# The factor of the second norm applied to the results of the fused projection instead of to its input

### Which function is being tuned?

```python
def rms_norm(x, g):
    y = x * lax.rsqrt(jnp.mean(x * x, axis=-1, keepdims=True) + NORM_EPS)
    return y * g
...
x = x + conv_mixer(rms_norm(x, norm_g[0]), ...)
h = rms_norm(x, norm_g[1])
u = h @ nsa_w_in            # 1024 -> q 1024, z 1024, kv 6 x 256, gate logits 48
q, z, kv, gl = jnp.split(u, ...)
o = g0 * compressed(q, kv[0:2]) + g1 * selected(q, kv[2:4]) + g2 * window(q, kv[4:6])
x = x + (o * silu(z)) @ nsa_w_out
y = rms_norm(x, final_norm_g)
```

### What does the change do?

`Hh` and `Hl` are split from x times the gain, with no `H2`; the factor rstd is kept as a row spread over the partitions (`RS`) and as a column (`rcol`), and is multiplied in where results leave PSUM. Queries and z now leave by VectorE (ScalarE applies Silu to z in SBUF). Tiles 0 and 1 take all products with `Hh` first, in the order `k_first` (features 4, 5, 0, 1, 2, 3, 6, 7), with the sums of squares between them, and then those with `Hl`. The PSUM pair of a feature tile is shifted by one, the last token weight's high words move to another address, and the low words of the third query tile's weights are made ahead of the wait for the compression. `keep_q(i)` writes `QT` from PSUM times a constant times `RS`, `scale_z(i)` writes `ZT` from PSUM times `RS`; each first waits for its tile.

```diff
-            sum_x(KT - 2)
-            sum_x(KT - 1)
-            pe.wait_ge(rstd_kept, 3)
-            spread(4, rstd4).then_inc(rstd_ready, 1)
...
-            for k in range(KT):
-                pe.wait_ge(hh_ready, k + 1)
-                pe.wait_ge(hl_ready, k + 1)
+            for i, k in enumerate(k_first):
+                pe.wait_ge(hh_ready, i + 1)
                 for n in range(2):
-                    mm = f_part(n, k, n, Hl)
+                    if i == 0:
+                        pe.wait_ge(x_added, 6 + n)
+                    for part, w in enumerate((ringEh[n][:, k, :], ringEl[:, n, k, :])):
+                        for dst, cols in halves(f_pair(n)):
+                            nc.tensor.matmul(dst, w, Hh[:, k, cols], start=(i == part == 0), stop=False)
+                if i in (3, 5):
+                    sum_x(KT - 2 if i == 3 else KT - 1)
+            for n in range(2):
+                for i, k in enumerate(k_first):
+                    pe.wait_ge(hl_ready, i + 1)
+                    for dst, cols in halves(f_pair(n)):
+                        mm = nc.tensor.matmul(dst, ringEh[n][:, k, :], Hl[:, k, cols], start=False, stop=(i == KT - 1))
+                mm.then_inc(f_done, 1)
+                if n == 0:
+                    pe.wait_ge(rstd_kept, 3)
+                    pe.wait_ge(x_added, KT)
+                    for j, bank in enumerate((6, 7, 0, 1)):
+                        mm = nc.tensor.matmul(ps[:, bank, 0:Q], ones[32 * j:32 * j + 1, :], rstd4[32 * j:32 * j + 1, :],
+                                              start=True, stop=True)
+                    mm.then_inc(rstd_ready, 1)
+            pe.wait_ge(rs_ready, 2)
+            for i in range(5):
+                mm = nc.tensor.matmul(ps[:, 0, i:i + 1], RS[0:1, first_of(i):first_of(i) + P], ones[0:1, 0:1],
+                                      start=True, stop=True)
...
+                nc.scalar.activation(Hh[:, k, :], X[:, k, :], ACT.Copy, scale=gains[:, 1, k:k + 1])
...
+            for b in range(2):
+                nc.scalar.activation(RS[:, 2 * Q * b:2 * Q * b + 2 * Q].rearrange("p (b q) -> p b q", b=2),
+                                     ps[:, 6 - 6 * b:8 - 6 * b, 0:Q], ACT.Copy).then_inc(rs_ready, 1)
...
-                nc.scalar.activation(split(QT[:, i, 0:NP_]), prompt_of(pair), ACT.Copy, scale=HD ** -0.5)
-                nc.scalar.activation(split(ZT[:, i, 0:NP_]), prompt_of(i % 2), ACT.Silu)
+                act.wait_ge(z_scaled, i + 1)
+                nc.scalar.activation(ZT[:, i, :], ZT[:, i, :], ACT.Silu).then_inc(zt_ready, 1)
...
-                normalized(H2[:, k, :], X[:, k, :], gains[:, 1, k:k + 1], ps[:, 4:8, 0:Q])
+                nc.vector.scalar_tensor_tensor(Hl[:, k, :], X[:, k, :], gains[:, 1, k:k + 1], Hh[:, k, :].bitcast(F32),
+                                               ALU.mult, ALU.subtract).then_inc(hl_ready, 1)
...
-                    nc.vector.tensor_copy(split(KTm[:, b, gp, 0:NP_]), prompt_of(n % 4))
+                    nc.vector.tensor_tensor(split(KTm[:, b, gp, 0:NP_]), prompt_of(pair), RSp, ALU.mult)
...
+            keep_q(0)
+            low_wE(FT_KV + 2)
+            keep_q(1)
             dve.wait_ge(comp_done, 1)
...
+            scale_z(FT_Z - 1)
             for r in (1, 0):
```

More of the change, by code:

```diff
@@ L195, in build @@
         assert s <= VSR
-        H2 = at("H2", [P, KT, T], G0 + KT * ROW)
         Hl = at("Hl", [P, KT, T], G0 + KT * ROW, F32R)
@@ L203, in build @@
         wtokh = at("wtokh", [P, KT - 1, VTOK], G0, F32R)
-        wtokh_last = at("wtokh_last", [P, VTOK], SMT, F32R)
+        wtokh_last = at("wtokh_last", [P, VTOK], 217728, F32R)
+        RS = at("RS", [P, T], SMT + 2 * P * 4)
         QT = at("QT", [P, 8, T], G0)
@@ L240, in build @@
         rsum = at("rsum", [P, 16], s); s += 64
-        gsc = at("gsc", [P, 16], s); s += 64
+        gsc = at("gsc", [P, 16], s)
+        rcol = at("rcol", [P, 5], s); s += 64
         m16 = at("m16", [P, HEADS], s); s += 64
@@ L339, in build @@
         wO_in = [sem(f"wO_in{i}") for i in range(KT)]
-        h2_ready = sem("h2_ready")
+        rs_ready = sem("rs_ready")
+        z_scaled = sem("z_scaled")
         hh_ready = sem("hh_ready")
@@ L381, in build @@
         kl1_last = sem("kl1_last")
-        steep_set = sem("steep_set")
+        tables_set = sem("tables_set")
         q_sharp = sem("q_sharp")
@@ L409, in build @@
         x2_added = sem("x2_added")
-        fold_set = sem("fold_set")
         rows_done = sem("rows_done")
@@ L415, in build, with f_pair, first_of @@
         y_ready = sem("y_ready")
+        k_first = (4, 5, 0, 1, 2, 3, 6, 7)
+        def f_pair(n):
+            return (n + 1) % 4
+        def first_of(i):
+            return min(i * P, T - P)
         def tok_bank(i):
-            return 2 * i if i < 4 else 2
+            return 2 * f_pair(i)
         def weights_at(u):
@@ L727, in _ @@
             pe.wait_ge(wEl_first, 2)
-            for k in range(KT):
-                pe.wait_ge(hh_ready, k + 1)
-                pe.wait_ge(hl_ready, k + 1)
+            for i, k in enumerate(k_first):
+                pe.wait_ge(hh_ready, i + 1)
                 for n in range(2):
-                    mm = f_part(n, k, n, Hl)
-                    if k == KT - 1:
-                        mm.then_inc(f_done, 1)
+                    if i == 0:
+                        pe.wait_ge(x_added, 6 + n)
+                    for part, w in enumerate((ringEh[n][:, k, :], ringEl[:, n, k, :])):
+                        for dst, cols in halves(f_pair(n)):
+                            nc.tensor.matmul(dst, w, Hh[:, k, cols], start=(i == part == 0),
+                                             stop=False)
+                if i in (3, 5):
[17 more added lines that the diff above has]
+                                      start=True, stop=True)
+            mm.then_inc(rstd_ready, 1)
             for n in range(2, FT_KV):
+                if n == 3:
+                    pe.wait_ge(rs_ready, 3)
                 if n >= 4:
                     pe.wait_ge(kv_kept, n - 3)
-                f_tile(n, n % 4)
+                f_tile(n, f_pair(n))
             pe.wait_ge(wTh_ready, KT)
@@ L745, in _ @@
                 else:
-                    pe.wait_ge(v_kept, 2)
-                first = min(i * P, T - P)
+                    pe.wait_ge(v_kept, 1)
+                first = first_of(i)
                 for k in range(KT):
@@ L798, in q_or_z @@
                     else:
-                        pe.wait_ge(zt_ready, i - 1)
+                        pe.wait_ge(z_scaled, i - 1)
                     if i == 0:
@@ L1032, in fold_rows @@
             def fold_rows():
-                pe.wait_ge(fold_set, 1)
+                pe.wait_ge(tables_set, 3)
                 pe.wait_ge(rows_kept, 1)
@@ L1198, in _, with high_h @@
                 high_wE(n)
+            def high_h(k):
+                nc.scalar.activation(Hh[:, k, :], X[:, k, :], ACT.Copy, scale=gains[:, 1, k:k + 1]).then_inc(hh_ready, 1)
             square_x(KT - 3)
+            for k in k_first[:2]:
+                high_h(k)
             square_x(KT - 2)
+            for k in k_first[2:7]:
+                high_h(k)
             square_x(KT - 1)
+            high_h(k_first[7])
             root(3)
-            for k in range(KT):
-                act.wait_ge(h2_ready, k + 1)
-                nc.scalar.activation(Hh[:, k, :], H2[:, k, :], ACT.Copy).then_inc(hh_ready, 1)
+            act.wait_ge(store_p, 16)
+            act.wait_ge(rstd_ready, 3)
+            for b in range(2):
+                nc.scalar.activation(RS[:, 2 * Q * b:2 * Q * b + 2 * Q].rearrange("p (b q) -> p b q", b=2),
+                                     ps[:, 6 - 6 * b:8 - 6 * b, 0:Q], ACT.Copy).then_inc(rs_ready, 1)
             act.wait_ge(wtok_in, 16)
-            act.wait_ge(store_p, 16)
             for k in range(KT):
@@ L1212, in _ @@
                 high_wE(k + 2)
+            act.wait_ge(rs_ready, 3)
             for i in range(5):
@@ L1216, in _ @@
                 nc.scalar.activation(V[0:rows.stop - rows.start, i, :].rearrange("p (b n) -> p b n", b=2),
-                                     ps[rows, tok_bank(i):tok_bank(i) + 2, 0:VH], ACT.Copy).then_inc(v_kept, 1)
+                                     ps[rows, tok_bank(i):tok_bank(i) + 2, 0:VH], ACT.Copy,
+                                     scale=rcol[rows, i:i + 1]).then_inc(v_kept, 1)
             act.wait_ge(v_kept, 5)
@@ L1234, in _ @@
                                      ACT.Silu, bias=pe_hid[:, kv:kv + 1]).then_inc(hid_ready, 1)
-            for i in range(FT_Q):
-                pair = 3 if i % 2 else 1
-                act.wait_ge(f_done, FT_KV + i + 1)
-                nc.scalar.activation(split(QT[:, i, 0:NP_]), prompt_of(pair), ACT.Copy, scale=HD ** -0.5)
-                nc.scalar.activation(QT[:, i, NP_:T], sample_of(pair), ACT.Copy, scale=HD ** -0.5).then_inc(q_kept, 1)
-                if i + 2 <= FT_Q:
-                    high_wE(FT_KV + i + 2)
```

(69 more changed lines are left out.)

### What did one profiled run look like?

How to read it: one execution, slowest core, us unless ns; L and a number is a source line. 1 busy time by engine, 2 the same in 40 slices (tenths; PEclk the granted TensorE clock), 3 DMA queues, 4 the chain that set the end, 5 groups by cost and what they waited for, 6 DMA issues and landing times.

```text
span 961.3 us, 19510 instructions
## 1 busy us (share of the span) xinstructions
PE 901.3 (94%) x7364; PEld 771.0 (80%) x7364; DVE 621.5 (65%) x1463; ACT 426.8 (44%) x835; POOL 382.7 (40%) x364
## 2 busy tenths in 40 slices
PE   4999999999999869999799999899989999999995
PEld 2999999999999629999799967899985666664574
DVE  4699999999999769321564041325368999974413
ACT  5545554555455277312322111224447888871102
POOL 2598888888788569001011000600045332200000
PEclk9999999999999988999899999999988999999998
DMA  9344543454354550324047301521228000315002
GB/s 373 112 112 126 170 144 110 128 174 137 110 134 130 182 193 1 133 98 171 1 176 182 83 1 40 215 88 63 66 79 284 2 1 2 110 46 219 1 1 93
DMA packets 43025, 107.86 MB, mean 112 GB/s; under 512 B 20675, under 2 KB 21731, under 8 KB 38531
## 3 DMA queue, kind: packets, MB, share of 16 engines
q1 hardware_dynamic: 42658, 106.20, 33.9%
q10 hardware_dynamic: 288, 0.54, 0.2%
HBM read 81.87 MB, written 12.17 MB: 98 GB/s over the span
## 4 chain that ended last, share of the span: by engine, by line
PE 86%; DVE 5%; POOL 3%; ACT 2%; issue 2%; DMA 0%; ACTq 0%; DVEq 0%
PE ps L601 57%; PE ps L997 6%; PE ps L902 4%; PE ps L881 3%; POOL C L1840 3%; PE ps L778 3%; PE ps L624 2%; PE ps L872 2%; PE ps L873 2%; DVE C L1424 1%; PE ps L842 1%; PE ps L570 1%; PE ps L895 1%; PE ps L774 1%; DVE S L1620 1%
## 5 line engine op out<-in xcount | busy, mean ns | idle before, releaser
L1367 DVE SCALAR_TENSOR_TENSOR ps<-VP,tapc,ps 128x512 f32<-128x512 f32 x245 | 184.6, 753 | 9.0 <-ACT ps L1124 4.0
L601 PE MATMUL ps<-Hh,ringAh 128*128 128x256 f32 (+1 forms) x768 | 161.0, 291 | 4.8 <-DVE Xl L1345 4.7
L601 PE MATMUL ps<-Hh,ringAl 128*128 128x256 f32 (+1 forms) x768 | 159.1, 288 | 0.0
L601 PE MATMUL ps<-Xl,ringAh 128*128 128x256 f32 (+1 forms) x768 | 157.9, 287 | 0.0
L1795 POOL TENSOR_TENSOR ringAl<-ringA,ringAh 128x1024 fp32r<-128x1024 f32 x48 | 114.8, 2408 | 58.2 <-ACT ringAh L1090 50.9
L601 PEld LDWEIGHTS ps<-Hh,ringAh 128*128 128x128 f32 x768 | 123.1, 189 | 17.8 <-issue 17.8
L601 PEld LDWEIGHTS ps<-Xl,ringAh 128*128 128x128 f32 x768 | 123.8, 189 | 0.0
L601 PEld LDWEIGHTS ps<-Hh,ringAl 128*128 128x128 f32 x768 | 122.9, 189 | 0.0
L601 PE MATMUL ps<-Hh,ringEh 128*128 128x256 f32 (+1 forms) x384 | 84.2, 302 | 7.1 <-DVE ringEl L1467 4.6
L601 PE MATMUL ps<-Hh,ringEl 128*128 128x256 f32 (+1 forms) x384 | 82.6, 298 | 0.0
L1090 ACT ACTIVATE ringAh<-ringA 128x1024 fp32r<-128x1024 f32 x48 | 50.6, 1061 | 61.0 <-PE ps L601 56.7
(11 more groups left out here) (255 smaller groups left out, 1918.7 us busy)
## 6 DMA issues: line engine op xcount, KB each, us to landing
ringA<-in_w_a SPq DMA_DIRECT2D x16, 1536.0 KB, 6.9
G<-VP SPq DMA_DIRECT2D x60, 256.0 KB, 4.8
ringE<-in_w_f SPq DMA_DIRECT2D x24, 512.0 KB, 3.6
ringC<-in_w_c SPq DMA_DIRECT2D x8, 1024.0 KB, 5.5
cache_cmp<-in_cache_cmp SPq DMA_DIRECT2D x32, 128.0 KB, 2.8
cache_sel<-in_cache_sel SPq DMA_DIRECT2D x16, 256.0 KB, 2.9
cache_win<-in_cache_win SPq DMA_DIRECT2D x1, 4096.0 KB, 14.5
out_win_s<-in_win_state SPq DMA_DIRECT2D x1, 4032.0 KB, 17.4
```

The costliest lines, as they stand in the source:

```text
L601: mm = nc.tensor.matmul(dst, w, x[:, cols], start=begins, stop=ends)
L1367: nc.vector.scalar_tensor_tensor(acc[:] if k == last else ps[:, 7], src, w, ps[:, 7], ALU.mult, ALU.add).then_inc(near_step, 1)
```

### How long did it take before?

| | |
|---|---|
| time, median of 3 runs | 964.8 us (963.51 to 965.4) |
| profiled execution's span | 961.3 us |
| PE busy | 901.3 us (94%) |
| DVE busy | 621.5 us (65%) |
| ACT busy | 426.8 us (44%) |
| POOL busy | 382.7 us (40%) |
| PE share of the chain that ended last | 86% |
| DVE share of that chain | 5% |
| stretch 465 to 473 us: PE busy, granted clock | 2.79 of 8 us, 0.83 |
| stretch 490 to 522 us: PE busy, granted clock | 32.00 of 32 us, 1.00 |
| stretch 590 to 610 us: PE busy, granted clock | 17.19 of 20 us, 1.00 |
| stretch 610 to 653 us: PE busy, granted clock | 43.00 of 43 us, 0.96 |

### What happened to the run time?

The edit saved 0.76% of the run time.

The changed kernel takes 955.95 us (median of 6 runs, 951.53 to 958.15) beside 963.85 us for the kernel before on the same chip: a ratio of 0.9924 with a 95% interval of 0.9900 to 0.9947, that is 5 to 10 us less. The profiled execution's span is 954.5 us, against 961.3.

What follows compares the result with a forecast made beforehand. TensorE was taken to bound the kernel, so its pauses and restart clock count. 964.8 - 7.0 (norm) - 3.6 (compression pause and clock) + 1.0 (late attention) = 955.2 us, range 951.0 to 959.5.

Steps and rivals of the forecast that it cites:

- The norm: From the last output product to projection tile 2: high-word products start without rstd, tile 2 starts at 481.3, gaining 7.0 us.
- the sums of squares, the spread and the column products: Between the 64 high-word products after the last output product: forecast to put about 1.8 us between them.
- The pause behind the compression: Before the third query tile: its weights' low words come earlier, gaining 2.8 us and perhaps 0.8 of clock.
- The clock term: Behind the compression's pause: perhaps 0.8 us of lost clock regained after it.
- The late start of the attention: End of z tiles: last scaling precedes 2.91 us of low keys; first score about 2.6 us later, about 1.0 left.
- The other side: Four softmax rounds: VectorE keeps TensorE waiting, 1.5 plus 1.7 us each, 13 us in all, near 968; slower 0.04.
- the forecast's two pauses: TensorE, norm to last z tile: works without a break except at the norm and behind the compression.

### Why was the prediction right, and where its sizes were off?

The main cause of the gain is that TensorE no longer stands still while the second norm's rstd is formed and spread: the products with the high words need only x and the gain, so they start 0.4 us behind the last output product. From the last output tile to tile 2 of the projection the kernel takes 29.9 us where it took 35.3. With the wait for rstd put back into the changed kernel, 3.8 of these 5.4 us were lost again, and the ratio to the kernel before went from 0.9924 to 0.9979, 5.3 us (the intervals leave room for 3.8). The other 1.6 us were not tried alone, but the traces hold them: in the kernel before TensorE waited 2.44 us more, behind the spread of rstd, for the words of the normalised input, and its 96 products took 0.8 us more at the lower clock than in the kernel with rstd put back; against that stand 1.3 us of products for rstd's column and a pause before tile 2 that is 0.3 us longer. So the earlier split of tile 2's weights gained nothing here. Nearly as much as the norm came from the query tiles' pause, below; the two together are more than the whole, because the attention's late start and a drop of the clock at tile 2 take some back.

**The norm, forecast at 7.0 us, measured 5.4.** The mechanism was right and the size was off. The prediction had tile 2 start 16.2 us after the output products; it was 17.8. Of these, 12.2 are products at full rate and 2.1 the pause before tile 2, against 2.2 that its sum left for it. The rest, the sums of squares, the spread and the column products that lie between, was put at 1.8 us and is 3.5. The largest single piece of that is the column of rstd: five products of one column took 1.27 us. The pause was then seen to be only order: with tile 2's weights split ahead of a token weight and of the column's copy, it vanished and tile 2 started 2.1 us earlier.

**The pause behind the compression, forecast at 2.8 us and perhaps 0.8 of clock, measured 2.8 and 1.6.** Making the third query tile's low words ahead of the wait for the compression is a small part of the diff, and put alone into the kernel before it took 4.2 us off (ratio 0.9956, 0.9935 to 0.9977). The clock term was set too low: the 336 products behind the pause took 43.71 us with it, and 41.98 to 42.13 in all five traces without it.

**The late start of the attention, forecast at 1.0 us, measured 1.6.** The order was read rightly: the low keys stand behind the last z tile's scaling. The first score came 4.6 us later, counted from the last transposes, and not 2.6; of that 1.6 us is left at the normalisation on VectorE that follows 18 to 19 us behind those transposes. What was missed is that the low keys then run beside GpSimd's preparation of the queries: the four subtractions took 5.07 us, not the 2.91 the prediction carried over from the trace before. With the low keys moved ahead they took 3.23 us, yet only 0.4 us was regained, because the scaling, and behind it Silu and the table load on ScalarE, then came later: the late start belongs to two engines, and clearing one shows the other.

**The other side, VectorE keeping TensorE waiting in the four softmax rounds with 13 us lost, did not come.** The stretch from the first softmax round to the last transposes took 58.0 us after 59.6, and TensorE was busy for all of it, with no wait. VectorE has slack there: it was busy 31.8 of 58.2 us. Its price held a misreading that did not matter: a drop of the clock was put at 1.7 us, as tiles 0 and 1 lost it, but their 96 products took 14.5 us where full rate needs 12.2, so 2.3 us.

**What the sum left out.** The terms measured give 5.4 + 2.8 + 1.6 - 1.6 = 8.2 us, against 9.6 forecast. The timed difference is 5 to 10 us by its interval, 7.3 at its middle. That 955.95 us lies so near the forecast of 955.2 is partly luck: the kernel before, taken as 964.8 us in the forecast, came out at 963.85 in the later runs, and that hides about 1 us of the gain that fell short. In the profiled pair 6.8 us remain, because the clock fell once more behind the pause at tile 2 (1.4 us), for which the forecast had no term; 1.6 us less in the softmax rounds and 1.8 us more ahead of the last output tile cancel. That drop is not firmly the change's own: it stood in two of three traces with the same pause. The stretch of the softmax rounds also moved by up to 6 us between the six traced executions, and the start of the last output tile by 2 us; with one trace of each kernel neither can be put down to an edit. A third pause of TensorE, 0.9 us ahead of the compression, which the forecast's two pauses pass over, stayed as it was.

### What carries over to other kernels?

A factor that belongs to a column of the input can be multiplied in behind a product, and then the reduction that forms it needs no longer stand before the product; look in the timeline for what the first product really waits for, and check that the helper products for the factor are small in time and not only in size. Where an engine works in order, look for a wait that stands ahead of work which does not need it: one such line alone was worth 4.2 us here, more than half of the 7.3 us that the whole change gained. Work that is moved to another time must be costed beside what runs at that time: here the same four subtractions took 2.91 us alone and 5.07 us beside GpSimd.

### What did the runs show of the hardware that was not expected?

Five one-column products, ten records in the trace, took 1.27 us, 0.127 us a record: as long as one of the projection's products of 256 to 288 columns (67.27/528 us).

VectorE's and GpSimd's work slowed each other: a 64x512 subtraction of two SBUF tensors took 0.69 us with GpSimd idle and up to 1.65 us beside it, and GpSimd's own 64x512 subtraction went from 1.26 to 1.62 us. Only the one that started second grew. In three traces alike the first low-key subtraction started 0.2 us ahead of GpSimd's and kept its 0.70 us while GpSimd's took 1.6; the next started inside GpSimd's and took 1.65. With the low keys moved ahead, the last of them started 0.07 us ahead of a GpSimd subtraction and took 0.68 us, and GpSimd's took 1.73.

The same wait of 2.13 us before tile 2 was followed by a mean granted clock of 0.85 over 11.7 us in two traces and of 1.00 in a third. The stretch of the softmax rounds took 54.9 to 61.1 us; its tiles of 48 products took 6.0 to 6.2 us at full clock and 7.7 where part of them ran at the lower of the two levels. What decides it from execution to execution stays open.
